# Output projection from high and low parts, and three experts' weights loaded behind it

## The chip, the cores and the metric

One core of a Trainium2 chip runs the whole kernel. The metric is the device time of one execution in microseconds (us). The engines are PE (TensorE), DVE (VectorE), ACT (ScalarE), POOL (GpSimd) and SP (SyncE, which issues most DMAs). Inputs, outputs and weights are float32.

## The reference

One layer of a streaming encoder on two chunks of rows: 528 prompt rows (16 meta rows and 512) and 32 sample rows that continue a stream with 1024 cached keys and values.

```python
h = rmsnorm(x, g_mix);  proj = h @ w_in            # 1024 -> 2560
u = a_val * sigmoid(a_gate)                         # group A, 512 channels
a_out = silu(layernorm(causal_dwconv(u_hist, conv_w, conv_b), ln_g, ln_b))
b_out = head_rmsnorm(stick_breaking(q, k_all, v_all, q_start), g_sb)   # group B, 8 heads of 64
x = x + concatenate([a_out, b_out], axis=-1) @ w_out                   # the output projection, 1024 x 1024
x = x + hier_moe(rmsnorm(x, g_ffn), ...)            # 4 groups of 8 experts, top 1 group, top 2 experts
# an expert: gu = h @ w_e_in[e] (1024 x 512); (silu(gu[:, :256]) * gu[:, 256:]) @ w_e_out[e] (256 x 1024)
y = rmsnorm(x, g_final)
```

The outputs are y of both chunks, the new keys and values, and the last 30 rows of u.

## The kernel before

The 576 columns of tokens (528, 16 of padding, 32) are five chunks: four of 128 rows and one of 64 (`ROWS`). Each engine has one list of instructions, written out by hand in its order, and semaphores tie the lists.

The stages are: input projection; attention, interleaved with the conv module; output projection, interleaved with the router; experts; end. The input projection already uses three products of rounded parts (float32r): high x high, high x low, low x high. A high part is a copy into a float32r tensor on ACT (`upper`, L1502) or DVE, a low part is a subtraction on DVE (`lower`, L1775). The v projection does so in L921, with 512 moving columns and 128 weight columns, the others in L956 with 288 moving columns.

The attention runs in steps `q` (`order`, 31 steps, one of which is the mean of the layer norm, `MEAN_AT` = 26). In a step PE makes scores, ACT takes Abs, Exp and Ln of them (`softplus_parts`, L1570 to L1574), DVE makes the softplus from it (L1869), POOL sums it over blocks of keys (L743), PE adds later keys (`reduce_later`, L1063 and L1066), ACT takes the weights (L1562), PE weighs the values (`weigh`, L1087). ACT's and DVE's lists have calls placed at given values of `q`.

`mixt` holds the 1024 inputs of the output projection as eight blocks k: 0 to 3 from the conv module (ACT, L1610, counted in `mixa_ready`), 4 to 7 from the heads (DVE, `heads_normed`, L1911 to L1913, counted in `mixb_ready`). `project(c, ks, ns)` multiplies chunk c's blocks ks into halves ns of 512 output columns, in float32; its order of blocks is `LATE` = (4, 5, 6, 7, 0, 1, 2, 3). Chunks 0 and 1 are begun while the last heads are being normed, between the transposes of k for the output (`turn_ko`). The chunk of 64 rows uses half of the array's columns for each half of the output (L1172). `res_done` counts chunks. Behind it come `residual` (DVE adds into x), `normed_h2`, `turn_h2`, `logits`, the choice of experts (`choose`), positions and the table by which POOL gathers rows.

The experts are taken in 16 pairs: `turn`, `gate_up` (L1361), `turn_act`, `down` (L1386). A w_expert_in is 2 MiB, a w_expert_out 1 MiB, 96 MiB in all. They go into 7 and 6 slots that lie over the memory of the stages before: slots 0 to 3 over `big`, 4 and 5 over `low`, one w_expert_in slot in `cw`. Expert e's w_expert_in lies in slot (2, 3, 0, 1, 4, 5, cw)[e % 7]. SP issues the loads in one list, between the stores of k, of the conv rows and of h2; a load into a used slot waits for `gu_done` or `y_done` of the pair that had it.

## Time and profile before

| | us |
|---|---|
| median of three runs (601.87 to 603.3) | 601.9 |
| the profiled execution | 601.35 |
| its span, first to last instruction | 599.6 |

| engine | busy us | share of the span |
|---|---|---|
| PE | 545.6 | 91% |
| PE weight load | 332.0 | 55% |
| DVE | 290.4 | 48% |
| ACT | 166.0 | 28% |
| POOL | 113.5 | 19% |

Busy shares are a mean over stages that have different limits, so they don't say what a stage waits for; the chain of waits, the windows and the queues of single stretches do. The core's mean granted TensorE clock is 0.972 of full speed.

### The profile page before, as it was taken

The numbers are of one execution on the slowest core, as the hardware profiler recorded it, in microseconds if no ns is written. First come the engines' busy times: TensorE is split into PE (matmuls) and PEld (weight loads), VectorE is DVE, ScalarE is ACT, GpSimd is POOL, SyncE is SP. The second block draws the span as 40 slices with busy tenths as digits, with TensorE's granted clock in tenths as the row PEclk, the third lists the DMA queues.
The fourth block names the chain that finished last, engine by engine and source line by source line (L and its number), as shares of the span: only waits on it lengthen the run. The fifth ranks groups of instructions, "written<-read, shape, count | busy, mean of one in ns | idle before, by whom it ended". The sixth has DMA issues, their size and how long they took to land.

```text
span 599.6 us, 7835 instructions
## 1 busy us (share of the span) xinstructions
PE 545.6 (91%) x3097; PEld 332.0 (55%) x3098; DVE 290.4 (48%) x496; ACT 166.0 (28%) x263; POOL 113.5 (19%) x181
## 2 busy tenths in 40 slices
PE   6999999999999898899999799999999778878993
PEld 5679999999765543444554674344443333333331
DVE  2862899998867546564455851211112110011147
ACT  4512123222766774652101111011010000000013
POOL 3100000312444240500100220221112210121003
PEclk9999999999999998899999779999999999889998
DMA  8805645301401500049743869999999999999995
GB/s 292 221 1 165 221 141 170 112 1 42 177 2 63 220 0 1 0 126 413 288 149 129 302 244 422 424 426 423 422 423 425 423 424 420 422 423 421 416 371 170
DMA packets 44188, 148.94 MB, mean 248 GB/s; under 512 B 7060, under 2 KB 23468, under 8 KB 35703
## 3 DMA queue, kind: packets, MB, share of 16 engines
q1 hardware_dynamic: 39687, 139.63, 60.1%
q0 software_dynamic: 4464, 8.80, 3.9%
q8 instruction: 25, 0.41, 0.3%
q14 instruction: 12, 0.10, 0.1%
HBM read 136.29 MB, written 19.59 MB: 260 GB/s over the span
## 4 chain that ended last, share of the span: by engine, by line
PE 64%; DMA 17%; DVE 8%; SPq 3%; ACT 3%; issue 3%; POOL 1%; DVEq 0%; POOLq 0%
PE ps L956 17%; PE ps L1361 10%; PE ps L1181 8%; DMA big<-in_w_expert_out 7%; PE ps L1386 6%; DMA low<-in_w_expert_out 5%; PE ps L921 3%; PE ps L1066 2%; SPq L599 2%; PE ps L1063 2%; DMA cw<-in_cache_v 2%; PE ps L1342 2%; DMA y_dram<-cw,low 1%; PE ps L1025 1%; PE ps L1087 1%
## 5 line engine op out<-in xcount | busy, mean ns | idle before, releaser
L1791 DVE SCALAR_TENSOR_TENSOR big<-low,cwt,big 128x590 f32<-128x590 f32 x120 | 95.1, 848 | 0.4
L2168 DVE TENSOR_TENSOR low<-low,ps 128x256 f32<-128x256 f32 x16 | 6.7, 421 | 173.7 <-ACT low L1653 173.7
L1361 PE MATMUL ps<-big,low 128*64 128x512 f32 x320 | 85.0, 593 | 3.0 <-issue 2.2
L956 PE MATMUL ps<-cw_r 128*128 128x288 f32 x256 | 73.0, 295 | 0.0
L956 PE MATMUL ps<-low_r,cw_r 128*128 128x288 f32 x256 | 72.8, 294 | 0.0
L956 PE MATMUL ps<-cw_r,big_r 128*128 128x288 f32 x256 | 72.7, 294 | 0.0
L1181 PE MATMUL ps<-cw,low 128*128 128x512 f32 x128 | 56.7, 594 | 0.2 <-DVE low L1913 0.2
L1386 PE MATMUL ps<-big,low 128*64 128x512 f32 x176 | 41.9, 618 | 14.3 <-DMA big<-in_w_expert_out 9.2
L1361 PEld LDWEIGHTS ps<-big,low 128*64 128x64 f32 x320 | 29.8, 137 | 45.4 <-issue 45.3
L956 PEld LDWEIGHTS ps<-cw_r 128*128 128x128 f32 x256 | 47.4, 188 | 0.4 <-issue 0.4
L956 PEld LDWEIGHTS ps<-cw_r,big_r 128*128 128x128 f32 x256 | 47.2, 188 | 0.0
L956 PEld LDWEIGHTS ps<-low_r,cw_r 128*128 128x128 f32 x256 | 47.2, 187 | 0.0
L1662 ACT ACTIVATE cw<-ps,low 128x1024 f32<-128x1024 f32 x16 | 17.8, 1114 | 98.1 <-PE ps L1386 98.1
L1361 PE MATMUL ps<-low 128*64 128x512 f32 x128 | 42.3, 593 | 0.7 <-issue 0.7
L1181 PEld LDWEIGHTS ps<-cw,low 128*128 128x128 f32 x128 | 23.8, 190 | 27.4 <-issue 26.8
L1653 ACT ACTIVATE low<-ps 128x256 f32<-128x256 f32 x16 | 6.1, 383 | 109.1 <-PE ps L1361 109.1
L1869 DVE SCALAR_TENSOR_TENSOR big<-ps,big 128x256 f32<-128x256 f32 (+4 forms) x30 | 19.0, 633 | 34.2 <-ACT big L1574 34.2
L1386 PEld LDWEIGHTS ps<-big,low 128*64 128x64 f32 x176 | 14.4, 141 | 34.7 <-issue 34.7
L685 POOL TENSOR_TENSOR stat<-stat,nhalf 128x1 f32<-128x1 f32 (+1 forms) x15 | 15.0, 1001 | 86.8 <-DVE stat L2012 38.7
L1361 PE MATMUL ps<-cw,low 128*64 128x512 f32 x64 | 28.2, 593 | 1.9 <-issue 1.9
L788 POOL CAST low<-low 128x1 int32<-128x1 f32 x16 | 2.9, 183 | 132.1 <-PE ps L1342 122.0
L699 POOL COPY big<-low 64x64 f32<-64x64 f32 x8 | 9.9, 1238 | 91.9 <-ACT low L1546 91.6
(281 smaller groups left out, 851.7 us busy)
## 6 DMA issues: line engine op xcount, KB each, us to landing
big<-in_w_expert_in SPq DMA_DIRECT2D x16, 2048.0 KB, 20.7
big<-in_w_expert_out SPq DMA_DIRECT2D x22, 1024.0 KB, 24.8
low<-in_w_expert_in SPq DMA_DIRECT2D x8, 2048.0 KB, 26.5
big<-in_w_in SPq DMA_DIRECT2D x20, 512.0 KB, 5.5
low<-in_w_expert_out SPq DMA_DIRECT2D x10, 1024.0 KB, 31.3
cw<-in_w_expert_in SPq DMA_DIRECT2D x4, 2048.0 KB, 28.3
big<-in_w_expert_in SPq DMA_DIRECT2D x6, 1024.0 KB, 35.5
y_dram<-big SPq DMA_DIRECT2D x9, 512.0 KB, 5.1
```

Of the source, the lines that this page charges most:

```text
L599: sp.dma_start(wi[e % WI_SLOTS][:, ks], w_ei[0, e].rearrange("(p k) n -> p k n", p=P)[:, ks]).then_inc(landed, 16)
L685: pool.tensor_tensor(t, t, nhalf[0:t.shape[0], :].broadcast_to(list(t.shape)), ALU.pow).then_inc(rstd_ready, 1)
L921: mm = pe.matmul(ps[:, 4 + c % 2, :], h[:, k, cols], wts[:, k, :], start=m == 0 and k == 0, stop=m == 2 and k == KD - 1, skip_group_check= ...
L956: return pe.matmul(ps[:, proj_bank(j) + half, 0:HALF], w[:, k, :], h[:, k, cols], start=first, stop=last, skip_group_check=True)
L1063: pe.matmul(ps[:, bank + a, P:n], nones[:, :], st["old"][:, a, c0 + P:512], start=False, stop=True, skip_group_check=True)
L1066: mm = pe.matmul(ps[:, bank + a, 0:n], ntri[:, :], el[s % 3][:, a, 0:n], start=False, stop=True, skip_group_check=True)
L1181: mm = pe.matmul(ps[0:w, 4 + 2 * (c % 2) + n, :], mixt[:, k, P * c:P * c + w], wout[:, k, 512 * n:512 * n + 512], start=k == LATE[0], stop ...
L1361: mm = pe.matmul(ps[TILE * half:TILE * half + TILE, gu_bank(g), :], xt[:, k, TILE * half:TILE * half + TILE], wi[(2 * g + half) % WI_SLOTS ...
L1386: mm = pe.matmul(ps[TILE * half:TILE * half + TILE, 4 + m, :], gact_t[:, k, TILE * half:TILE * half + TILE], wo[(2 * g + half) % WO_SLOTS] ...
L1662: act.activation(yg[b].rearrange("p (m n) -> p m n", m=2), ps[:, 4:6, :], ACT.Copy, scale=gat[b]).then_inc(yg_ready, 1)
L1791: ins = dve.scalar_tensor_tensor(conv[:, i, :], u[:, i, j:j + CW], cwt[:, i, j:j + 1], conv[:, i, :], ALU.mult, ALU.add)
L1869: dve.scalar_tensor_tensor(of_step(el[s % 3], st), scored(st), 0.0, of_step(za[s % 2], st), ALU.max, ALU.add).then_inc(el_ready, 1)
```

## The change

The output projection takes three products of rounded parts where it had one in float32. ACT makes the high parts of the eight blocks of w_out (`upper_wout`) and of the mixes (`upper_mix`), DVE the low parts (`lower_wout`, `lower_mix`), at places in their lists: five of the weight blocks in attention steps, the rest behind. The short chunk's high and low parts lie side by side as 128 weight columns (`mix4`), so each product gives the rows of the high part and of the low part, and `residual` adds both; its two halves count in `res_done` apart. The rounded parts need memory in `big`, so the slots of three experts come free only behind the projection, and some loads move in SP's list. h2t becomes two buffers of one chunk; headsum, ko and co move.

```diff
+WOUT_ORDER = (4, 5, 0, 6, 7, 1, 2, 3)
+MIX_ORDER = (4, 5, 6, 7, 0, 1, 2, 3)
+UPPER_WOUT_AT = {20: (4,), 21: (5,), 22: (0,), 26: (6, 7, 1)}
+LOWER_WOUT_AT = {21: 4, 22: 5, 23: 0, 27: 6, 28: 7, 29: 1}
...
+        wout_hi = [end_r[:, lo - 14336:lo - 13312] if lo >= 14336 else big_r[:, lo:lo + 1024]
+                   for lo in (22528, 23552, 8192, 9216, 10240, 11264, 14336, 15360)]
+        wout_lo = [cw_r[:, 1024 * k:1024 * k + 1024] for k in range(KD)]
+        mix_hi = [big_r[:, 12288 + 512 * k:12800 + 512 * k] for k in range(NI)]
+        mix_hi += [low_r[:, 4608 + COLS * i:5120 + COLS * i] for i in range(NI)]
+        mix_lo = [ht_lo[:, k, 0:512] for k in range(KD)]
+        mix4 = end_r[:, 16704 - 14336:17728 - 14336].rearrange("p (k a t) -> p k a t", k=KD, a=2)
...
             load_router()
             load_wi(2)
-            load_wi(3)
-            load_wo(0)
+            load_wo(0, (0,))
             store_small()
...
-            load_wi(0)
+            load_wi(1)
             for c in range(NC):
                 if c == 4:
-                    sp.wait_ge(res_done, NC)
-                    load_wi(4)
+                    sp.wait_ge(res_done, NC + 1)
+                    load_wi(0)
+                    load_wo(0, (1,))
+                    load_wi(3)
                 sp.wait_ge(h2_ready, c + 1)
                 sp.dma_start(h2_dram[P * c:P * c + ROWS[c], :], h2[c % 2][0:ROWS[c], :]).then_inc(h2_stored[c % 2], 16)
-                if c == 1:
-                    load_wi(1)
-                elif c == 2:
-                    load_wo(1)
+            load_wi(4)
+            load_wo(1)
             load_wi(6)
...
+                cols = slice(P * c, P * c + P)
                 for n in ns:
                     for k in ks:
-                        if n == ns[0]:
-                            ready(k)
-                        mm = pe.matmul(ps[0:w, 4 + 2 * (c % 2) + n, :], mixt[:, k, P * c:P * c + w],
-                                       wout[:, k, 512 * n:512 * n + 512], start=k == LATE[0], stop=k == LATE[-1],
-                                       skip_group_check=True)
+                        if c < 2 and n == ns[0]:
+                            pe.wait_ge(w_hi_ready, wout_at(k))
+                            pe.wait_ge(w_lo_ready, wout_at(k))
+                            pe.wait_ge(ht_hi_ready, mix_at(k))
+                            pe.wait_ge(ht_lo_ready, mix_at(k))
+                        for m, (h, w) in enumerate(((mix_hi, wout_hi), (mix_hi, wout_lo), (mix_lo, wout_hi))):
+                            mm = pe.matmul(ps[:, 4 + 2 * (c % 2) + n, :], h[k][:, cols], w[k][:, 512 * n:512 * n + 512],
+                                           start=k == LATE[0] and m == 0, stop=k == LATE[-1] and m == 2, skip_group_check=True)
...
+            def project_short():
+
+                pe.wait_ge(ht_hi_ready, NC + KD + 1)
+                pe.wait_ge(ht_lo_ready, NC + KD + 1)
+                for n in range(2):
+                    for k in LATE:
+                        for m, w in enumerate((wout_hi, wout_lo)):
+                            mm = pe.matmul(ps[:, 4 + n, :], mix4[:, k].rearrange("p a t -> p (a t)"),
+                                           w[k][:, 512 * n:512 * n + 512], start=k == LATE[0] and m == 0,
+                                           stop=k == LATE[-1] and m == 1, skip_group_check=True)
                     mm.then_inc(res_done, 1)
...
-                    pe.wait_ge(wout_loaded, 16)
-                    project(0, LATE[0:2])
+                    project(0, LATE[0:1])
             turn_ko(0)
             turn_ko(1)
             pe.wait_ge(lnv_ready, 1)
-            project(1, LATE[0:2])
+            project(1, LATE[0:1])
+            project(0, LATE[1:2])
+            project(1, LATE[1:2])
             head_sums(3)
...
+            def upper_wout(k):
+
+                if k == WOUT_ORDER[0]:
+                    act.wait_ge(wout_loaded, 16)
...
+                act.copy(wout_hi[k], wout[:, k, :]).then_inc(w_hi_ready, 1)
...
+                act.copy(mix_hi[k], mixt[:, k, 0:512]).then_inc(ht_hi_ready, 1)
...
+                for k in UPPER_WOUT_AT.get(q, ()):
+                    upper_wout(k)
+                if q == MEAN_AT + 2:
+                    upper_mix(4)
             ln_roots()
+            upper_mix(5)
             head_roots(2)
+            upper_wout(2)
+            upper_wout(3)
+            upper_mix(6)
             head_roots(3)
...
+            silu_mix(0)
+            silu_mix(1)
+            upper_mix(7)
+            silu_mix(2)
+            silu_mix(3)
+            for k in range(NI):
+                upper_mix(k)
+            act.wait_ge(mixa_ready, NI)
+            act.copy(mix4[:, :, 0, :], mixt[:, :, 512:COLS]).then_inc(ht_hi_ready, 1)
...
+                dve.tensor_tensor(wout_lo[k], wout[:, k, :], wout_hi[k].bitcast(F32), ALU.subtract).then_inc(w_lo_ready, 1)
...
+                dve.tensor_tensor(mix_lo[k], mixt[:, k, 0:512], mix_hi[k].bitcast(F32), ALU.subtract).then_inc(ht_lo_ready, 1)
...
+                if q in LOWER_WOUT_AT:
+                    lower_wout(LOWER_WOUT_AT[q])
+                if q == MEAN_AT + 3:
+                    lower_mix(4)
             variances()
+            lower_mix(5)
             pair_out(3)
             head_squares(3)
             heads_normed(2)
...
             copy_ko(1)
+            lower_mix(6)
             heads_normed(3)
             normed(2)
             normed(3)
-            for c in range(2, NC):
-                copy_ko(c)
+            lower_wout(2)
+            lower_mix(7)
+            lower_mix(0)
+            copy_ko(2)
+            lower_mix(1)
+            lower_wout(3)
+            copy_ko(3)
+            lower_mix(2)
+            lower_mix(3)
+            copy_ko(4)
             copy_co(0)
             copy_co(1)
...
                     for n in range(2):
                         cols = slice(512 * n, 512 * n + 512)
-                        dve.tensor_tensor(x[0:w, c, cols], x[0:w, c, cols], ps[w * n:w * n + w, 4 + n, :], ALU.add).then_inc(x2_ready, 1)
+                        dve.wait_ge(res_done, c + 1 + n)
+                        link(dve.tensor_tensor(x[0:w, c, cols], x[0:w, c, cols], ps[0:w, 4 + n, :], ALU.add))
+                        dve.tensor_tensor(x[0:w, c, cols], x[0:w, c, cols], ps[w:2 * w, 4 + n, :], ALU.add).then_inc(x2_ready, 1)
```

`wout_at(k)` and `mix_at(k)` are the counts that the semaphores have when block k of the given order is ready.

## Rows read from the trace of the kernel before

**Rows 1.** Slices of 15 us over the whole span: what the DMA queues moved.

```profile
GB/s 292 221 1 165 221 141 170 112 1 42 177 2 63 220 0 1 0 126 413 288 149 129 302 244 422 424 426 423 422 423 425 423 424 420 422 423 421 416 371 170
```

**Rows 2.** Chain that ended last: start us, length us, what.

```profile
455.06 40.17 DMA big<-in_w_expert_out
...
495.32 3.65 PE ps L1386 x16
...
524.85 32.23 DMA low<-in_w_expert_out
...
557.17 3.67 PE ps L1386 x16
```

**Rows 3.** Timeline of SP: start us, length us, queue, line, what.

```profile
331.19 0.33 SPq L553 DMA_DIRECT2D low<-in_w_expert_in  x1
336.50 0.51 SPq L576 DMA_DIRECT2D h_dram<-low  x1
...
350.42 0.33 SPq L553 DMA_DIRECT2D low<-in_w_expert_in  x1
...
360.69 0.80 SPq L553 DMA_DIRECT2D big<-in_w_expert_in  x2
...
373.30 0.81 SPq L553 DMA_DIRECT2D big<-in_w_expert_in  x2
```

**Rows 4.** Windows: length; busy (x) of PE, PEld, DVE, ACT, POOL; PEclk, DMA share, GB/s.

```profile
255.33:331.17 75.84, 75.59 (x271) 37.88 (x270) 40.05 (x90) 19.17 (x26) 6.54 (x15) 1.00 0.58 220
331.19:350.42 19.23, 15.60 (x139) 14.58 (x140) 15.42 (x66) 4.75 (x10) 5.81 (x6) 0.67 0.68 244
350.42:557.17 206.75, 182.68 (x907) 77.78 (x906) 33.88 (x65) 21.34 (x29) 36.66 (x74) 0.98 1.01 420
```

**Rows 5.** DMA issues of 255 to 331.1 us: KB each, median us to landing.

```profile
big<-in_w_expert_in SPq DMA_DIRECT2D x4, 2048.0 KB, 10.5
big<-in_w_expert_out SPq DMA_DIRECT2D x4, 1024.0 KB, 12.9
...
out<-big SPq DMA_DIRECT2D x4, 256.0 KB, 14.5
```

**Rows 6.** Timeline of POOL.

```profile
345.69 0.19 POOL L788 CAST low<-low 128x1 int32<-128x1 f32 x1 [10.09 <-DVE low L2116]
```

**Rows 7.** DMA issues of 331.15 to 560 us.

```profile
cw<-h_dram,low POOLq DMA_INDIRECT x16, 10.1
```

**Rows 8.** Chain that ended last, around the products of each kind.

```profile
29.93 5.59 PE ps L921 x24
...
36.16 3.93 PE ps L921 x16
...
274.82 13.74 PE ps L1181 x32
...
324.13 7.04 PE ps L1172 x32
```

**Rows 9.** Groups by line and shape: busy us, mean ns, idle before.

```profile
L1775 DVE TENSOR_TENSOR big_r<-big,cw_r 128x1024 fp32r<-128x1024 f32 x16 | 19.4, 1220 | 8.3 <-ACT cw_r L1507 8.3
...
L1507 ACT CAST cw_r<-big 128x1024 fp32r<-128x1024 f32 x16 | 16.8, 1048 | 19.3 <-PE ps L956 19.2
```

**Rows 10.** Timeline of PE.

```profile
211.09 1.56 PE L1063 MATMUL ps<-big,negs 128*128 128x384 f32 x4 [0.41 <-DVE big L1869]
...
244.74 1.32 PE L1063 MATMUL ps<-big,negs 128*128 128x256 f32 x4 [1.71 <-POOL big L743]
...
264.23 1.02 PE L1140 MATMUL ps<-big 128*128 128x512 f32 x2
```

**Rows 11.** Timeline of ACT.

```profile
234.19 1.02 ACT L1562 ACTIVATE big<-ps 128x1024 f32<-128x1024 f32 x1 [6.36 <-PE ps L1066]
```

**Rows 12.** Timeline of DVE.

```profile
239.64 4.01 DVE L1841 TENSOR_TENSOR low<-big 128x576 f32<-128x576 f32 x4
...
269.00 0.75 DVE L1913 SCALAR_TENSOR_TENSOR low<-low,vt,big 128x512 f32<-128x512 f32 x1
```

More of the change, by code:

```diff
@@ L74, in build, with sb_rounded @@
         x = sb("x", [P, NC, D])
-        def sb_rounded(name, cols):
-            with nc.sbuf_tensor(name, [P, cols], F32R) as t:
-                return t
+        def sb_rounded(name, cols, before=0):
+            with ExitStack() as own:
+                if before:
+                    own.enter_context(nc.sbuf_tensor(name + "_before", [P, before], F32))
+                return own.enter_context(nc.sbuf_tensor(name, [P, cols], F32R))
         low_r = sb_rounded("low_r", 4608 + 4096)
         low = sb("low", [P, 14256])
-        cw_r = sb_rounded("cw_r", 4608 + 1024 * HSLOTS)
+        cw_r = sb_rounded("cw_r", 8192)
         cw = sb("cw", [P, 8192])
         big_r = sb_rounded("big_r", 14336)
+        end_r = sb_rounded("end_r", 24576 - 14336, before=14336)
         big = sb("big", [P, 4 * 6144])
@@ L114, in build @@
         kt = qk[:, NI:2 * NI, :]
-        h2t = qk
+        h2t = [lowf[:, 6912 + 1024 * b:7936 + 1024 * b].rearrange("p (k t) -> p k t", k=KD) for b in range(2)]
         ckt = cw[:, 0:4096].rearrange("p (i s) -> p i s", i=NI)
@@ L162, in build @@
         otsq = part(21824, 256)
-        headsum = part(24192, P)
-        ko = [part(14336 + 512 * b, 512) for b in range(4)] + [part(22080, 512)]
-        co = [part(22592, 512), part(23104, 512)]
+        headsum = part(22080, P)
+        ko = [part(6144 + 512 * b, 512) for b in range(4)] + [part(20032, 512)]
+        co = [part(20544, 512), part(21056, 512)]
         h2 = [vflat[:, 0:1024], uflat[:, 0:1024]]
@@ L384, in build, with wout_at, mix_at @@
         lnv_ready = sem("lnv_ready")
+        def wout_at(k):
+            return WV_PARTS + 16 + WOUT_ORDER.index(k) + 1
+        def mix_at(k):
+            return NC + MIX_ORDER.index(k) + 1
         N_CONST = 16
@@ L553, in load_wi, with load_wo @@
                 sp.dma_start(wi[e % WI_SLOTS], w_ei[0, e].rearrange("(p k) n -> p k n", p=P)).then_inc(wi_loaded[e % WI_SLOTS], 16)
-            def load_wo(g):
-                for e in (2 * g, 2 * g + 1):
+            def load_wo(g, halves=(0, 1)):
+                for e in (2 * g + half for half in halves):
                     if e >= WO_SLOTS:
@@ L774, in _ @@
                 if c == 4:
-                    pool.wait_ge(res_done, NC)
+                    pool.wait_ge(res_done, NC + 1)
                     pool.memset(cw[:, 0:1024 * ROW_BUFS], 0.0).then_inc(zero_ready, 1)
@@ L1162, in project @@
             def project(c, ks, ns=(0, 1)):
-                w = ROWS[c]
-                def ready(k):
-                    if c == 0 or c == 1:
-                        pe.wait_ge(mixa_ready if k < NI else mixb_ready, k + 1 if k < NI else k - 2)
-                if w < P:
-                    for k in ks:
-                        for n in ns:
-                            mm = pe.matmul(ps[w * n:w * n + w, 4 + n, :], mixt[:, k, P * c:P * c + w],
-                                           wout[:, k, 512 * n:512 * n + 512], start=k == LATE[0], stop=k == LATE[-1],
-                                           skip_group_check=True)
-                    mm.then_inc(res_done, 1)
-                    return
+                cols = slice(P * c, P * c + P)
@@ L1319, in _ @@
             pe.wait_ge(x2_ready, 3)
-            project(4, LATE)
+            project_short()
             turn_h2(3)
@@ L1604, in _, with silu_mix @@
                     head_roots(NORM_AT.index(q - 1))
+                for k in UPPER_WOUT_AT.get(q, ()):
+                    upper_wout(k)
+                if q == MEAN_AT + 2:
+                    upper_mix(4)
             ln_roots()
+            upper_mix(5)
             head_roots(2)
+            upper_wout(2)
+            upper_wout(3)
+            upper_mix(6)
             head_roots(3)
-            for i in range(NI):
+            def silu_mix(i):
                 act.wait_ge(norm_ready, i + 1)
@@ L1616, in copy_h2t @@
                 act.wait_ge(h2_turned, c + 1)
-                act.copy(h2t[:, :, P * c:P * c + w],
+                if c >= 2:
+                    act.wait_ge(logit_done, c - 1)
+                act.copy(h2t[c % 2][:, :, 0:w],
                          ps[:, 0:2, :].rearrange("p b (k t) -> p (b k) t", t=P)[:, :, 0:w]).then_inc(h2t_ready, 1)
@@ L2207, in add_experts @@
                 w = ROWS[c]
-                dve.wait_ge(res_done, NC + c + 1)
+                dve.wait_ge(res_done, NC + 1 + c + 1)
                 dve.wait_ge(y_loaded[c], 32)
```

25 lines of the change are left out of this document (21 added, 4 removed).

## The prediction

> **What bounds the kernel now.** I read the 40 slices first. From slice 24 (360 us) to the last but one the DMA queues move 371 to 426 GB/s; between 255 and 360 us a slice moves between 126 and 413 [rows 1]. PE is near full almost everywhere, so the slices alone don't say who ends last. The chain of waits does: after 455 us it holds one piece of 40.17 us and one of 32.23 us, both transfers of w_expert_out, and the last but one pair of experts goes down at 557.17, when its weights land [rows 2]. The pair before by four went down at 495.32 [rows 2]: 61.85 us for four pairs of 6 MiB, 15.46 us a pair, while a pair whose weights had landed early costs PE 12.6 us (SP's loads that wait for gate and up of pairs 0 and 1 go at 360.69 and 373.30 [rows 3]). The windows agree: from 350.42 to 557.17 the DMA share is 1.01 at 420 GB/s, PE is idle 24 of 206.75 us [rows 4].
>
> So two limits follow each other. Up to the end of the output projection (res_done, seen by SP at 331.19) PE is full: in 255.33 to 331.17 it is busy 75.59 of 75.84 us [rows 4]. Behind it the expert weights are a stream, and the end of the kernel is the start of that stream, plus what it must still carry, plus a tail of 42.4 us (599.6 less 557.17) that the change doesn't touch. In 331.19 to 350.42 the queues moved only 244 GB/s [rows 4]. With T for the moment at which SP sees the projection done, before has T = 331.19 and the stream's end at T + 226.0.
>
> **Part 1: expert loads moved behind T.** Up to 331.1 before issued four w_expert_in of 2 MiB and four w_expert_out of 1 MiB [rows 5]: 12 of 96 MiB. The new list has experts 2 and 1's w_expert_in and expert 0's w_expert_out ahead of T, 5 MiB; experts 0 and 3's w_expert_in and expert 1's w_expert_out come behind `res_done`, and experts 2 and 3's w_expert_out, which before went behind h2 chunk 2, come behind those. Seven MiB (7.34 MB) more stand behind T. At 420 GB/s that is 17.5 us; by the pair period (15.46/6 = 2.58 us per MiB, gathers included) it is 18.0. Part is paid from a gap: in 331.19 to 350.42 the queues used 244/420 of 19.23 us, so 8.1 us lay free, and the new order fills them, as 11 MiB are issued within about 7 us of T' and then last to T' + 28 us. Net 17.5 - 8.1 = +9.4 us from T to the end of the stream. Bounds: +6.6 if only start-up goes faster still (425 GB/s and another 2 us of thin start at 350.42 saved), +12 if the stream breaks once for 2.5 us (see rival B). Everything lands in time for PE: gate and up of pair 0 want experts 0 and 1, the first load behind T'.
>
> The issues queue on SP: three loads ahead of the last h2 store. That store, issued about 5.3 us after T' (336.50 against 331.19 [rows 3]), now lies behind 5 MiB. The kernel shows what that costs: k stores of 256 KB behind 6 MiB took 14.5 us [rows 5]. 5 MiB at 2.58 us a MiB end at about T' + 14, the store at T' + 15.5. The table from which POOL gathers was ready at 345.69, T + 14.5 [rows 6], so this costs the first gather 1 us. The first gather then runs among the loads: 10.1 us is the median of 16 gathers [rows 7], while in before SP, which waits for the first one, went on at 350.42 [rows 3], 4.7 us after the table, POOL's index and issue included. PE starts pair 0 some 6 to 9 us later after T'. This costs the end nothing as long as wi 7 and 8, which wait for gate and up of pair 0 (360.69, T + 29.5 [rows 3]), come before the queued 15 MiB are through at about T' + 40: T' + 29.5 + 8 = 37.5. The cover is 2 to 3 us. The Trainium skill, "DMA: Bandwidth & Descriptors", section "Queues, rings and completion order", says that each DMA engine takes turns between its queues by packets, so a gather of POOL's queue doesn't wait for all of SP's; by it the gather would be at the short end of the range above, and by plain queueing behind 6 MiB it would be 15 us and open a gap of some 4 us.
>
> **Part 2: the projection's products.** Before, a 128x512 product in f32 is two records: 32 records take 13.74 us, 0.429 each, 0.859 a product [rows 8]. There are 64 (4 chunks, 8 k, 2 halves): 54.97 us. Now each is three products of rounded parts. Of that kind the kernel has the v projection: 24 records in 5.59 us, 0.233, and 16 in 3.93, 0.246 [rows 8]. I take 0.240: 192 x 0.240 = 46.1 us, 8.9 less (bounds 7.9 and 10.2). The short chunk was 32 records in 7.04 us [rows 8] and is now 32 products of full width: 7.7, +0.6. PE's own work shrinks by 8.2 us.
>
> **Part 3: what feeds them.** Rounding a 128x1024 weight row block costs ACT 1.05 us, the low part costs DVE 1.22 us [rows 9]; the mixes are half as wide and I put them a little over half, 0.6 and 0.68. Eight weight blocks and eight mixes each: ACT 8 x 1.05 + 8 x 0.6 = 13.2 us, DVE 8 x 1.22 + 8 x 0.68 = 15.2. Both engines are half empty in these stretches; the question is order.
>
> In the attention steps: the first rounding (step 20) stands on ACT ahead of step 21's Abs/Exp/Ln, whose DVE follower ended PE's wait at 211.09 [rows 10]: +1.05 us on the path. The next two sit in slack, and the three of step 26 in ACT's idle 6.36 us before 234.19 [rows 11]: nothing. On DVE, k=6's low part lies before step 28's softplus (+0.3) and k=7's before step 29's, which began right behind four squares (239.64 to 243.65) and kept PE, with POOL's sum, waiting to 244.74 [rows 10, 12]: +1.2 there, of which step 30, tied to ACT's later chain, takes back some 0.6. I count +2.0 for the attention (bounds +1, when DVE's slack holds, and +5, when all four that stand near the path are paid in full: 1.05 + 3 x 1.22). The row that speaks for more: the squares beside POOL's sums took 4.01 us for four [rows 12]. The Trainium skill, "SBUF — State Buffer", section "SBUF: two separate sides", has DVE operations with two SBUF inputs and POOL operations that read SBUF exclude each other for a whole instruction; by it each low part could hold a POOL sum up to 1.2 us, and the sum would be +1.2 to +2.4 worse. The rows on DVE's squares agree in kind.
>
> In the stretch behind the attention, PE now waits where it waited 0.25 us: the pair (6) products need the low part of mix 6, which is on DVE behind refine, two norms and two copies. By the durations of before DVE reaches it at 268.1 (heads_normed(3) is three operations of which the last begins at 269.00 [rows 12]; it follows half a microsecond later now), while PE, with 1.44 us per product set instead of 1.72, is through the sums of head 3 at 264.7 (before 264.23 and its 1.02 [rows 10]): 3.4 us idle. Behind it mix 7's low part comes at 273.4 against PE at 272.8, and the third and fourth k copy, now between low parts, hold the conv transposes until 277.3: 0.5 us. From there on PE is the later one and stays full, as before. Together 4.6 us of waits (bounds 1 and 8). The residual of the short chunk has two adds more, but the first two lie beside the second half's products, and the stream starts at res_done, not there: 0. h2t's two buffers and the moved headsum, ko and co change no duration I can find: 0.
>
> **The sum.** T' - T = -8.2 + 4.6 + 2.0 = -1.6 us (bounds about -8 and +5). End: -1.6 + 9.4 = +7.8 us. The profiled execution took 601.35 us (span 599.6 and 1.75 around it): 609.15. The median of the three runs is 0.55 above it: 609.7 us.
>
> **Rivals.** A. *The seven MiB are hidden* (the other side). If PE's own order of pairs, not the bytes, set the end, everything would follow T': 601.9 - 1.6 = 600.3, or 597 with T' at -5. For it: DMA was idle between 305 and 345 us in parts, slices 20 and 21 at 149 and 129 GB/s [rows 1], and nothing in them says that the seven MiB were needed early. Against: share 1.01 from 350 us on, and both long DMA pieces of the chain [rows 2]. It decides when T' comes more than 9.4 us earlier than T, or when the stream's end has slack it doesn't show. 7%.
> B. *The stream breaks once*: gather 0 late and PE's clock low after its wait (in 331.19 to 350.42 the granted clock was 0.67 [rows 4], a mean of its two levels), so pair 0's gate and up takes longer than 7.1 us and wi 7 comes at T' + 41 or later: +2 to +4, 612.5. For it: a cover of only 2 to 3 us. Against: in 350.42 to 557.17, which begins right behind that stretch, it is 0.98 [rows 4]. 15%.
> C. *Casts on the attention's path*: +5 instead of +2, and longer waits behind it: 613. For it ACT-DVE-PE rings in the chain; against, idle 6.36 us on ACT. 13%.
> D. *T' early*: 0.233 a product and hardly a wait, T' - T = -8: 603.3. For it PE's piece at 29.93 [rows 8]; against, the order of DVE, which is fixed by the list. 8%.
> My forecast 57%.
>
> **Numbers.** 609.7 us. Range 603.5 to 614: down to D, up to C, leaving out A and the two together. What a measurement tells from no change is about 0.3%, 1.8 us. Faster: half of A and a quarter of D, 0.05; same: the rest of A and half of D, 0.08; slower 0.87.
>
> **What would show it.** Right: SP issues the load after res_done within 3 us of 329.6; the queues move over 400 GB/s from there on without a hole, and PE becomes DMA-bound about pair 6 instead of 8; the last down of pair 14 starts near 565; PE idle of 3 to 4 us ahead of the k=6 products; L1181's successor at 0.24 us each. Wrong: a stream end that follows T' (A), a hole between T' + 30 and T' + 45 (B), an attention that ends 4 us or more late (C), or T' under 325 (D).

## The result, and the profile after

After takes 610.09 us, the median of six runs (606.59 to 611.75); before took 601.88 in the six beside them. Ratio 1.0132, 95% interval 1.0104 to 1.0159: 1.3% slower, +8.2 us. The forecast was 609.7 and 603.5 to 614. The profiled execution of after took 608.6 us, 1.5 under its median; its span is 606.9.

The slices of 15 us, GB/s row of after's page:

```profile
GB/s 290 217 1 188 194 154 192 72 1 89 127 2 145 134 0 1 0 245 206 95 36 145 423 424 424 424 424 422 423 419 426 424 422 420 425 420 423 415 364 162
```

Against [rows 1], three slices from 273 us on carry less (206, 95 and 36 where before has 413, 288 and 149), and the two from 334 us on are full (423 and 424 where before has 302 and 244): what was loaded early now runs behind T'.

SP's timeline of after, the five loads and stores that answer to [rows 3]:

```profile
328.07 0.34 SPq L573 DMA_DIRECT2D big<-in_w_expert_in  x1
...
333.89 0.51 SPq L597 DMA_DIRECT2D h_dram<-low  x1
...
353.92 0.33 SPq L573 DMA_DIRECT2D low<-in_w_expert_in  x1
358.56 0.80 SPq L579 DMA_DIRECT2D low<-in_w_expert_out  x2
366.51 0.81 SPq L573 DMA_DIRECT2D big<-in_w_expert_in  x2
```

T' is 328.07 (T was 331.19), and gate and up of pair 0 are seen done at 366.51, T' + 38.4 against T + 29.5. I call that moment the first release: it frees the slots into which the rest of the stream goes.

Windows of after in the columns of [rows 4] (length; busy of PE, PEld, DVE, ACT, POOL; clock; DMA share; GB/s):

```profile
254.24:328.07 73.83, 69.40 (x343) 55.48 (x342) 48.74 (x102) 25.77 (x37) 6.98 (x15) 0.98 0.35 127
328.07:353.92 25.85, 15.96 (x142) 14.71 (x140) 15.88 (x67) 4.75 (x10) 5.84 (x6) 0.67 0.97 395
353.92:366.51 12.59, 12.59 (x81) 6.41 (x82) 5.00 (x20) 0.00 (x0) 1.47 (x4) 0.73 1.00 418
366.51:380.00 13.49, 12.77 (x66) 5.83 (x66) 2.40 (x4) 1.88 (x3) 1.20 (x2) 1.00 1.01 424
380.00:563.53 183.53, 157.68 (x757) 65.87 (x757) 26.39 (x41) 19.49 (x26) 34.15 (x68) 0.99 1.01 423
```

Behind T' the queues move 395 GB/s at once, where they moved 244. There is no hole up to 563.53. The first 25.85 us are those in which PE has little to do (15.96 busy) and its granted clock is 0.67, a mean of its two levels; it is still only 0.73 in the stretch with pair 0.

The chain that ended last, after:

```profile
268.82 4.45 PE ps L1191 x12
...
274.14 2.90 PE ps L1191 x12
...
278.51 5.56 PE ps L1191 x24
...
333.89 10.64 DMA h_dram<-low
344.91 0.85 issue
345.75 8.07 DMA cw<-h_dram,low
353.87 1.97 PE ps L1364 x8
355.84 2.40 PE ps L1315 x40
358.24 8.23 PE ps L1383 x32
...
461.19 40.76 DMA big<-in_w_expert_out
...
531.50 31.92 DMA low<-in_w_expert_out
563.53 3.67 PE ps L1408 x16
```

Two things are to be seen. The two long transfers of w_expert_out from [rows 2] are there again, 40.76 and 31.92 us, and the down of pair 14 starts at 563.53 where it started at 557.17. And a new piece stands in front of pair 0: the store of the last h2 chunk took 10.64 us, the gather of its rows 8.07. The difference of the two profiled spans, 7.3 us, splits at these marks (both kernels ran once under the profiler; how far each mark moves from one execution to the next stands further down):

| from ... to | before | after | difference |
|---|---|---|---|
| start to head sums 2 (PE) | 253.40 | 254.24 | +0.8 |
| head sums 2 to T | 77.79 | 73.83 | -4.0 |
| T to the first release | 29.50 | 38.44 | +8.9 |
| first release to down of pair 14 | 196.48 | 197.02 | +0.5 |
| down of pair 14 to the end | 42.4 | 43.4 | +1.0 |

T to the first release splits again. The table for the gathers stands at T + 14.5 [rows 6] and T' + 16.6 (+2.1); from there to the gathered rows 4.7 and 9.3 us (+4.5); from there to gate and up 3.2 and 4.3 (+1.1); gate and up 7.1 and 8.3 (+1.2). The last two are PE at the low level of its clock. The rows are PE's timeline, after:

```profile
353.87 1.97 PE L1364 MATMUL ps<-ident,cw 128*128 128x128 f32 x8 [5.81 <-DMA cw<-h_dram,low]
355.77 2.47 PE L1315 MATMUL ps<-low,cw 128*64 128x16 f32 x40
358.17 8.30 PE L1383 MATMUL ps<-big,low 128*64 128x512 f32 x32
```

The bracket gives PE's idle time before the row and what ended it: 5.81 us for the gather. PE's filler products (`WARM`: multiplications of the identity that only keep PE busy) had ended by then, and turn (0) ran in 1.97 us, where before it took 1.22 right behind the filler.

### The profile page after: what moved, and what is told of

The parts are those of the page before. It is cut to its first block, busy times and chain, and to the rows that moved or that the text cites. A ratio compares the mean times of both kernels' runs of the same rounds, so it can differ in the third digit from the quotient of the medians.

```text
span 606.9 us, 8040 instructions
## 1 busy us (share of the span) xinstructions
PE 535.9 (88%) x3161; PEld 347.7 (57%) x3162; DVE 308.6 (51%) x515; ACT 178.3 (29%) x280; POOL 117.6 (19%) x181
## 4 chain that ended last, share of the span: by engine, by line
PE 59%; DMA 19%; DVE 10%; ACT 4%; SPq 4%; issue 3%; POOL 1%; DVEq 0%; POOLq 0%; ACTq 0%
PE ps L975 17%; PE ps L1383 10%; DMA big<-in_w_expert_out 7%; PE ps L1408 6%; PE ps L1191 6%; DMA low<-in_w_expert_out 5%; PE ps L940 3%; SPq L618 2%; DMA big<-y_dram 2%; PE ps L1085 2%; DMA h_dram<-low 2%; PE ps L1364 2%; DVE big L1932 2%; PE ps L1082 1%; DMA y_dram<-cw,low 1%
## 5 line engine op out<-in xcount | busy, mean ns | idle before, releaser
L704 POOL TENSOR_TENSOR stat<-stat,nhalf 128x1 f32<-128x1 f32 (+1 forms) x15 | 14.5, 972 | 82.7 <-DVE stat L2104 32.7
L1383 PEld LDWEIGHTS ps<-low 128*64 128x64 f32 x128 | 14.0, 137 | 19.0 <-issue 19.0
L1364 PEld LDWEIGHTS ps<-ident,cw 128*128 128x128 f32 x128 | 14.4, 146 | 18.2 <-issue 12.2
```

Of the source, the lines that this page charges most:

```text
L704: pool.tensor_tensor(t, t, nhalf[0:t.shape[0], :].broadcast_to(list(t.shape)), ALU.pow).then_inc(rstd_ready, 1)
L1364: mm = pe.transpose(ps[:, k // 4, P * (k % 4):P * (k % 4) + P], xg[g % ROW_BUFS][:, P * k:P * k + P], ident[:, :])
L1383: mm = pe.matmul(ps[TILE * half:TILE * half + TILE, gu_bank(g), :], xt[:, k, TILE * half:TILE * half + TILE], wi[(2 * g + half) % WI_SLOTS ...
```

## Theories

By these marks the release alone accounts for the whole loss, and by the prediction's sum the bytes alone do, +9.4. Both can't be added. *Bytes*: from T' on 15 MiB stand in front of the first release's loads instead of 8, and the stream ends at T' + 235.5 whatever PE does. *Release*: what is issued behind the first release is the same in every kernel, so the stream ends a fixed time behind it, and the release comes late because store, gather and clock suffer from the loads. *Two limits*: the end is the later of both, and both have moved by about 9 us; then taking either away must give next to nothing.

## Experiments

Each was timed beside before, in 6 or 12 executions, one of them profiled. The slowest execution of a kernel lies 2 to 7 us above its fastest, so the medians are read with the positions in the traces. A position is that of one execution, which need not be a typical one (e6's was its fastest, 602.4 us; f2's its slowest, 608.6), so moments are compared within an execution, from T' or from the release. These are the positions, in us ("down 14" is the start of the down of pair 14); "Lowest" is the least that the queues moved in any of the ten 4 us windows from T' + 12 to T' + 52, in GB/s: a low number is a hole in the stream around the release.

| kernel | median | ratio, interval | T' | release | T' to release | release to down 14 | T' to down 14 | lowest |
|---|---|---|---|---|---|---|---|---|
| before | 601.9 | | 331.19 | 360.69 | 29.5 | 196.5 | 226.0 | 74 |
| after | 610.1 | 1.0132, 1.0104-1.0159 | 328.07 | 366.51 | 38.4 | 197.0 | 235.5 | 408 |
| e1 loads moved only | 613.3 | 1.0176, 1.0131-1.0222 | 329.55 | 371.66 | 42.1 | 196.3 | 238.4 | 226 |
| e2 six MiB out | 608.1 | 1.0097, 1.0064-1.0131 | 330.7 | 368.13 | 37.4 | 196.2 | 233.6 | 152 |
| e3 expert 4 out | 611.6 | 1.0140, 1.0104-1.0175 | 330.75 | 372.56 | 41.8 | 195.9 | 237.7 | 163 |
| e4 h2 store first | 612.9 | 1.0169, 1.0135-1.0202 | 330.91 | 369.91 | 39.0 | 197.9 | 236.9 | 397 |
| e5 filler longer | 610.2 | 1.0124, 1.0094-1.0155 | 330.73 | 368.55 | 37.8 | 198.6 | 236.5 | 365 |
| e6 = e2 and e5 | 605.7 | 1.0055, 1.0033-1.0077 | 327.0 | 362.10 | 35.1 | 195.9 | 231.0 | 189 |
| e7 casts in slack | 611.2 | 1.0146, 1.0120-1.0172 | 327.74 | 369.95 | 42.2 | 196.4 | 238.6 | 250 |
| e8 all small mends | 608.6 | 1.0103, 1.0075-1.0130 | 327.31 | 366.58 | 39.3 | 196.0 | 235.3 | 317 |
| f1 before, table later | 603.5 | 1.0020, 0.9996-1.0045 | 330.63 | 359.87 | 29.2 | 198.8 | 228.1 | 72 |
| f2 = e2, table later | 606.7 | 1.0077, 1.0049-1.0106 | 330.8 | 365.67 | 34.9 | 198.8 | 233.6 | 193 |
| f3 = f2, gather alone | 605.8 | 1.0056, 1.0033-1.0080 | 330.9 | 363.56 | 32.7 | 199.9 | 232.6 | 159 |
| f4 = e8, table later | 611.3 | 1.0140, 1.0103-1.0176 | 329.70 | 368.84 | 39.1 | 197.8 | 236.9 | 340 |

Where SP issued nothing at T' (e2, e6, f2, f3), T' is taken from PE, which reaches the filler products behind the projection 0.8 us after T' in the kernels that have both.

**e1, the loads alone.** The kernel before with the SP hunk of the change and nothing else:

```diff
-            load_wi(3)
-            load_wo(0)
+            load_wo(0, (0,))
...
-                    load_wi(4)
+                    load_wi(0)
+                    load_wo(0, (1,))
+                    load_wi(3)
```

> The kernel before with the new order of SP's loads alone (12 MiB ahead of the projection's end become 5), its projection untouched. Theory 'bytes': the projection still ends at T = 331.2, 15 MiB must pass from there before the load that waits for pair 0, so the stream ends at T + 235.5 as in the changed kernel, not T + 226.0: +9.5 us, 611.4. Rival 'PE sets the end, the loads are hidden': 601.9, no change. Rival 'the order of the stores decides': the last h2 store stands behind 5 MiB, pair 0 ends its gate and up at T + 38.4 instead of T + 29.5: +8.9, nearly the same time, to be told apart by the two runs that follow.

613.3 us: the loads alone cost 10.6 us by the ratio, where 9.5 were expected. After's median is 3 us lower, but the intervals overlap, and 2.9 us of the difference of the two traces lie behind T' (down 14 at T' + 238.4 and T' + 235.5), where the projection has no part. So it isn't shown that the new projection gives anything back. It saves 3.1 to 4.0 us from the head sums to T' (77.79 in e1 as in before, 73.8 to 74.7 in the eight executions with the changed code up to T'), and loses part of that in the attention. The last h2 store of e1 took 11.71 us and its first gather 9.88, PE was idle 9.54 us and ran gate and up in 9.60 us. So the loads delay the release in the old kernel too, without the new products.

**e2 and e3, fewer bytes.** e2 never loads experts 0 and 3's w_expert_in and experts 1 and 3's w_expert_out, e3 leaves out expert 4's w_expert_in; the products read the other expert of the pair, so that part of y is another.

```diff
+WI_LEFT = (0, 3)
+WO_LEFT = (1, 3)
...
+                if e in WI_LEFT:
+                    return
```

> The changed kernel, but the loads of experts 0 and 3's w_expert_in and 1 and 3's w_expert_out are left out, and their matmuls read the weights of the other expert of the pair: 6 MiB less behind the projection's end. Theory 'bytes, then the first release': 9 MiB are through at about T' + 25, so the stream must wait for gate and up of pair 0, which without congestion comes at T' + 29.5 as before; the end follows the projection: 3.1 us under before, 598.8 (597 to 600). Rival 'bytes alone, however few': 6 x 2.5 = 15 us under the changed kernel, 595. Rival 'bytes are not the limit': 610, unchanged.

> The changed kernel without the 2 MiB load of expert 4's w_expert_in (its matmuls read expert 5's), which stands behind the last h2 store: the store and the table come when they did. Theory 'bytes': the stream has 2 MiB less; the cover between the end of the queued loads (about T' + 42) and the release by pair 0 (T' + 38.4) is 3 to 4 us, so the end comes 3 to 5 us earlier: 606. Rival 'release by pair 0 decides': 610, no change.

Both missed: 608.1 where 598.8 was expected, 611.6 where 606 was. Six MiB (6.29 MB) are 14.9 us of stream at 423 GB/s, and the median fell by 2. Two MiB gave nothing. That rules out *bytes* alone. In e3's windows (columns as above) the queues thin out twice, to 224 and to 227 GB/s, ahead of the release at 372.56 and around it, and are full behind it:

```profile
330.75:354.00 23.25, 16.19 (x141) 14.87 (x139) 15.81 (x67) 4.75 (x10) 5.87 (x6) 0.71 0.96 392
354.00:362.00 8.00, 3.60 (x40) 3.27 (x40) 1.23 (x1) 0.00 (x0) 0.00 (x0) 0.54 0.65 224
362.00:370.00 8.00, 8.00 (x35) 2.89 (x34) 3.77 (x19) 0.00 (x0) 1.47 (x4) 0.61 0.96 378
370.00:374.00 4.00, 3.89 (x22) 1.62 (x18) 0.49 (x2) 0.39 (x1) 0.18 (x1) 1.00 0.74 227
374.00:568.49 194.49, 171.16 (x813) 71.50 (x813) 28.28 (x44) 20.98 (x28) 35.13 (x69) 0.98 1.01 421
```

**e4 and e5, an earlier release.** e4 issues the last h2 chunk's store behind one load instead of three, e5 keeps PE at work with 36 filler products instead of 12 until the gather lands.

```diff
                     load_wi(0)
-                    load_wo(0, (1,))
-                    load_wi(3)
...
+            load_wo(0, (1,))
+            load_wi(3)
             load_wi(4)
```

```diff
-WARM = 12
+WARM = 36
```

> The changed kernel with the last h2 store of SP's list behind only one load (expert 0's) instead of three; the other two follow it. The store lands at about T' + 8 instead of T' + 16.6, the gather goes with the table at T' + 14.5, pair 0 is 2 us earlier. Theory 'bytes': nothing is gained, 610 (609 to 611), a hole of under 1 us in the queues ahead of the store. Rival 'release by pair 0 decides': 2 us less, 608.

> The changed kernel with 36 instead of 12 matmuls of the identity ahead of pair 0, so that PE stays busy while the first gather runs and pair 0's transposes, gate table and gate and up go at the higher clock: pair 0's release about 3 us earlier (1.0 + 1.0 + 1.2 us by the rows at either level). Theory 'two limits that lie level, bytes just behind the release': the 15 MiB still end at about T' + 38, so at most 1 to 2 us are gained: 609 (607.5 to 610). Rival 'the release alone decides': 3 us less, 607. Rival 'neither': 610.

Neither gained. In e4 the table stood at T' + 15.0 instead of 16.6, but the gather (9.13 us) and gate and up (9.38) took it back. In e5 turn (0) took 1.09 us and gate and up 7.09, as at the full clock before, and the release came at T' + 37.8, the earliest of all kernels that carry the whole 96 MiB in the new order. The stream didn't follow: it ended 198.6 us behind the release, 2.4 more than in e1 to e3, and T' + 236.5, with no window under 365 GB/s. That speaks against *release* alone. e5's windows, up to its release, and behind it:

```profile
330.73:368.55 37.82, 31.23 (x270) 25.35 (x269) 20.80 (x87) 4.75 (x10) 7.33 (x10) 0.82 0.97 394
368.55:374.00 5.45, 4.73 (x26) 2.39 (x28) 1.98 (x3) 0.39 (x1) 1.19 (x2) 1.00 1.02 428
374.00:567.18 193.18, 170.90 (x798) 70.87 (x795) 26.91 (x42) 20.99 (x28) 34.02 (x68) 0.96 1.01 423
```

**e6, both.** The edits of e2 and e5 together.

> The kernel of e2 (experts 0 and 3's w_expert_in and 1 and 3's w_expert_out left out, matmuls read the other expert's) with 36 instead of 12 matmuls of the identity ahead of pair 0. In e2 the queues had a hole ahead of the release, so there the release decides. Theory 'the release decides where bytes are few': pair 0's turn, gate table and gate and up cost 1.0 + 1.0 + 2.3 us less, the end comes 4 us earlier: 604 (603 to 605.5), with the stream's end 196 us behind the release as in all runs so far. Rival 'the clock in this stretch costs nothing at the end': 608.1, no change.

605.7, just above its range, and 4.4 under after, with intervals that don't meet. From e2 to e6 the release moved by 2.3 us (T' + 37.4 to T' + 35.1) and down 14 by 2.6. Its stream ends 195.9 us behind its release. The seven kernels with a hole of 317 GB/s or less around an undisturbed pair 0 (before, e1, e2, e3, e6, e7, e8) end 195.9 to 196.5 us behind the release; the three without one (after, e4, e5) end later behind it and between T' + 235.5 and 236.9. Two limits fit all ten: the later of release + 196.2 and, where 15 MiB stand behind T', about T' + 236 (earlier where fewer bytes do). The second number rests on three executions that differ by 1.4 us.

The windows from T' to down 14 say the same in bytes; one line each of before, after, e2 and e6:

```profile
331.19:557.17 225.98, 198.28 (x1044) 92.36 (x1044) 49.29 (x131) 26.09 (x39) 42.47 (x80) 0.95 0.98 405
328.07:563.53 235.46, 199.00 (x1043) 92.82 (x1042) 49.67 (x132) 26.12 (x39) 42.65 (x80) 0.94 1.01 420
330.70:564.29 233.59, 203.88 (x1043) 94.27 (x1042) 49.81 (x132) 26.12 (x39) 42.66 (x80) 0.93 0.96 397
327.00:558.02 231.02, 206.75 (x1092) 98.47 (x1090) 49.71 (x132) 26.12 (x39) 42.45 (x80) 0.94 0.97 401
```

Length times GB/s gives 91.5 MB for before, 98.9 for after, 92.7 for e2, 92.6 for e6. At 423 GB/s, the pace of after from 380 us on, these take 216, 234, 219 and 219 us. What is left of each window is queue time that was not used: 9.7 us in before, 1.7 in after, 14.4 in e2, 12.0 in e6; by the same reckoning 4.5 in e1 and 2.8 in e5. So e2's 15 us fewer of transfers came back as 13 us more of unused time ahead of the release's loads.

**e7 and e8, can the change be mended?** e7 moves roundings of w_out's blocks into slack of ACT and DVE; e8 adds DVE's order (low part of mix 6 ahead of two norms and two copies), 30 filler products and 1.5 MiB issued ahead of T'.

```diff
-UPPER_WOUT_AT = {20: (4,), 21: (5,), 22: (0,), 26: (6, 7, 1)}
-LOWER_WOUT_AT = {21: 4, 22: 5, 23: 0, 27: 6, 28: 7, 29: 1}
+UPPER_WOUT_AT = {22: (4, 5), 26: (0, 6, 7, 1)}
+LOWER_WOUT_AT = {22: (4, 5), 26: (0, 6), 29: (7, 1)}
```

> The changed kernel with the attention's casts moved into idle stretches: high parts of w_out blocks 4 and 5 in step 22, of 0, 6, 7 and 1 in step 26; low parts of 4 and 5 in step 22, of 0 and 6 in step 26, of 7 and 1 in step 29. PE's waits before steps 21, 29 and 30's sums fall back (1.15 to 0.4, 2.92 to 1.7, 1.18 to 0). Theory 'casts on the chain cost 1.6 to 2.5 us, and the end follows the projection's end one for one': 607.9 (607 to 609). Rival 'the attention hides them': 610.

> The changed kernel with e7's placement, the low part of mix 6 directly behind refine and of mix 7 directly behind normed(2) on DVE, the k copies 2 and 3 earlier, 30 matmuls of the identity ahead of pair 0, and 1.5 MiB (half of expert 3's w_expert_in, half of expert 2's w_expert_out) loaded ahead of the projection's end into memory that is free there. T' some 4 us earlier (2.2 from the attention, 1 to 2 from the wait for mix 6), the bytes behind it 3.75 us less and the release 3 us earlier: 603 (601 to 605.5), still not under the kernel before. Rival 'release and bytes can't be gained together': 606.

Both missed. In e7 the first two of PE's waits fell as expected, to 0.40 and 1.72 us, but the third grew from 1.18 to 2.40. Its attention is 52.8 us long instead of 53.5, and its release came at T' + 42.2 (idle 7.79 us, gate and up 9.61 us), so nothing arrived at the end: 611.2. e8's better order of DVE split PE's one wait of 3.98 us into 1.46 and 2.11: 0.4 us won. Its release decides (196.0), and 1.5 MiB fewer behind T' are worth nothing then. 608.6 can't be told from after's 610.1.

**f1 to f4, the release by a shorter path on PE.** The sums of the gate table (1.48 us on PE) move behind gate and up of pair 0. f1 does it to before, f2 to e6 with 24 filler products, f4 to e8. f3 is f2 with expert 2's w_expert_out issued only when the first gather has landed.

```diff
             turn(0)
-            gate_table()
             for g in range(PAIRS - 1):
                 gate_up(g)
+                if g == 0:
+                    gate_table()
...
                 act.wait_ge(gu_done, g + 1)
+                if g == 0:
+                    act.wait_ge(gates_summed, 1)
```

The second piece is ACT's silu of pair 0, which now waits for the sums too. POOL's, DVE's and SP's lists change with it: the third gather and DVE's `further_tiles` go ahead of the gates, and SP no longer waits for the gates before it loads experts 4 and 5's w_expert_out.

> Kernel before with PE's sums of the gate table (1.48 us, 40 records) behind gate and up of pair 0 instead of ahead of it; silu(0) waits for them, POOL's third gather goes ahead of the gates, SP takes experts 4 and 5's w_expert_out as soon as the gate entries are there. Theory of two limits: before's stream ends at its first release (SP's load behind gate and up of pair 0) + 196.0 to 196.5 us, and by bytes it could end near T + 218. So the release 1.5 us earlier after T (T + 28.0) brings the end 1.5 us earlier: 600.3 against 601.8, ratio 0.9975. Rival, bytes alone: the same 96 MiB behind the same T end at the same time, 601.8. Second rival: gate and up of pair 1 comes no earlier than before, so the second release holds the stream: same.

> Kernel after without the loads of 6 MiB (experts 0 and 3's w_expert_in, experts 1 and 3's w_expert_out), 24 instead of 12 filler products, and the sums of the gate table behind gate and up of pair 0. With 36 filler products the same kernel took 605.7 us, its first release was at T' + 35.1, of which 1.7 us were filler products that outlasted the gather. Release decides: T' + 32, stream's end at release + 196.0, 602.6 us. Bytes decide (with 6 MiB less they allow T' + 219): nothing would change, 605.7.

> As the run before it, and expert 2's w_expert_out is issued only once the first gather has landed, so that behind T' there stand two w_expert_in and the h2 store as in the kernel before. If the expert loads in flight make the gather slow (7.1 us from its issue there, 3.6 in the kernel before), it lands within 4 to 5 us of its issue and the release comes 2 to 3 us earlier again: T' + 29 to 30, 600 us, which is the new projection with none of the cost of its loads. If the gather is slow for another reason, 602.6 as the run before.

> All 96 MiB, the kernel with all the small mends (608.6 us, release T' + 39.3, end at release + 196.0 and T' + 235.3), and the sums of the gate table behind gate and up of pair 0. Release 1.5 to 2.5 us earlier, T' + 37.3. But by bytes the stream ends at T' + 235.5 at the earliest, less 1.5 MiB issued early (-4.2): T' + 231.3. Two limits: release decides by little, end at T' + 233.3, 606.8. Bytes alone: no change, 608.6. Release alone, as in the kernel before, would also be 606.8; the hole in front of the release tells whether bytes had anything to do.

All missed (f4's 611.3 by 4.5 us), and f1 shows why. PE's timeline of f1 around pair 0, the window of 5 us in which its clock was at the low level, and that of the hole behind it:

```profile
352.75 7.09 PE L1361 MATMUL ps<-big,low 128*64 128x512 f32 x32 [1.41 <-DVE low L2166]
359.64 1.46 PE L1293 MATMUL ps<-low,cw 128*64 128x16 f32 x40
...
363.38 0.44 PE L1371 MATMUL ps<-ident,low 128*128 128x128 f32 x2 [1.26 <-DVE low L2171]
364.54 6.65 PE L1386 MATMUL ps<-big,low 128*64 128x512 f32 x16 [0.72 <-DVE low L2177]
```

```profile
365.00:370.00 5.00, 5.00 (x14) 1.58 (x12) 0.42 (x1) 0.00 (x0) 0.00 (x0) 0.50 1.02 432
375.00:380.00 5.00, 4.43 (x26) 1.86 (x22) 0.95 (x3) 0.39 (x1) 0.18 (x1) 1.00 0.87 297
```

The table had been cover: DVE copies the turned rows in that time, and without it PE waits 1.41 us for the copy. The release came 0.3 us earlier after T, not 1.5. Then pair 0's activation came later too, and PE waits 1.26 us more. A row of ACT in before and one in f1 name a cause for that:

```profile
345.67 1.28 ACT L1653 ACT_TABLE_LOAD   x1
```

```profile
361.20 1.28 ACT L1656 ACT_TABLE_LOAD   x1 [16.03 <-PE ps L1293]
```

The load of the activation's function table (1.28 us) ran in ACT's idle time in before. In f1 it stands behind the added wait for the sums, between them and the silu at 362.49; in f2 and f3 it stands at 367.02 and 364.89 in the same way. So this second wait comes from where ACT's new wait stands, not from the order on PE; no run moves the table load back to test it. Behind these waits the granted clock fell to 0.50, and down of pair 0 took 6.65 us where it took 3.65. The next slots came free 4.8 us late (378.09 against 373.30), a hole of 297 GB/s opened at 375 and the stream ended at T + 228.1. f2, f3 and f4 carry the same fault (down of pair 0 in 5.33 to 5.35 us), so their medians don't test the release. f3 against f2 still tells one thing: with 1 MiB less beside it, the time from the table to the landed gather fell from 8.5 to 6.4 us. The release came 2.2 us earlier after T'. The gather gave under 1 us of that, as PE's filler products ran on until 354.0, and 1.3 came from gate and up at the full clock (7.09 us for 8.43). In the median it is 1 us, inside the intervals.

No kernel here beats before. What remains open is whether the new projection without any load cost would: e6 and f3, with six MiB less, still end 3 to 4 us behind before, their releases at T' + 35.1 and 32.7 against 29.5.

## Why the prediction was right, point by point, and where it wasn't

*Products.* Taken at 0.240 us, 24 of them run in 5.56 and 5.57 us: 0.232. 192 take 44.5 us, 10.4 less than before where I had 8.9. 0.233 was the value of [rows 8] that I set aside.

*Waits behind the attention.* 3.4 us expected ahead of the k = 6 products at 268.1, 3.98 measured at 268.82; turn of the conv rows begins at 277.46 (277.3). What the step left out is the clock behind the wait: the 12 products at 268.82 took 4.45 us, 0.37 each, the 24 at 278.51 0.232 each. That is 1.7 us more.

*Casts in the attention.* +2.0 expected. From the same PE instruction (201.43 before, 200.74 after) to the head sums it is 51.97 and 53.50 us: +1.5, at granted clocks of 0.93 and 0.97; against e1, which ran it at 1.00 in 50.37, it is +3.1. PE's waits, after:

```profile
211.15 1.56 PE L1082 MATMUL ps<-big,negs 128*128 128x384 f32 x4 [1.15 <-DVE big L1932]
...
246.08 1.13 PE L1082 MATMUL ps<-big,negs 128*128 128x256 f32 x4 [2.92 <-DVE big L1932]
...
250.27 1.53 PE L1082 MATMUL ps<-big,negs 128*128 128x384 f32 x4 [1.18 <-DVE big L1932]
...
268.82 0.77 PE L1191 MATMUL ps<-end_r,low_r 128*128 128x512 f32 x1 [3.98 <-DVE low_r L1986]
```

211.15 waits 1.15 where [rows 10] have 0.41 (+0.7 for the 1.05 expected), 246.08 waits 2.92 where they have 1.71 (+1.2, as expected). 250.27 has no such wait in before, but 1.69 us of it in e1, so it isn't added by the casts. The three waits together are 1.45 us longer than in e1. DVE's and POOL's rows of after beside the second, and last the POOL copy of before that answers to the one at 247.06:

```profile
243.75 1.41 DVE L1981 TENSOR_TENSOR cw_r<-cw,end_r 128x1024 fp32r<-128x1024 f32 x1
...
245.95 2.25 DVE L1981 TENSOR_TENSOR cw_r<-cw,end_r 128x1024 fp32r<-128x1024 f32 x1
```

```profile
245.70 1.41 POOL L741 TENSOR_TENSOR big<-big,low 128x576 f32<-128x576 f32 x1
247.06 1.39 POOL L761 COPY big<-big 128x256 f32<-128x256 f32 x1
```

```profile
245.92 0.40 POOL L742 COPY big<-big 128x256 f32<-128x256 f32 x1
```

The low part that began 0.25 us behind a POOL sum took 2.25 us, one beside other POOL rows 1.41, the six others 1.22. It ended 1.1 us behind the POOL sum's end at 247.1, as if it had stood still until then. The POOL copy that began in the meantime took 1.39 us instead of 0.40 and ended 0.25 us behind the low part. The Trainium skill, "SBUF — State Buffer", section "SBUF: two separate sides", has the two exclude each other for a whole instruction; this trace agrees, and in both directions: the later of the two stood, once DVE and once POOL.

*T' - T.* -1.6 expected, -3.1 between the profiles, of which 0.7 is only an earlier start of that execution (the same instruction at 200.74 and 201.43). The sizes missed were 1.5 us of products and 0.5 of casts, less 1.7 of cold products; the 0.5 that is left I can't assign. But -3.1 is one draw. Up to T' the code of after also runs in e2 to e6, f2 and f3: T' is 327.0, 328.07 and six times 330.7 to 330.9, 330.0 in the mean. The code of before also runs in e1 and f1: 331.19, 329.55 and 330.63, 330.5 in the mean. So T' - T is nearer -0.5 than -3.1, and not clear of the scatter. That it came out at more than the forecast gain in the profiled pair is luck; over these executions the change hardly shortens the way to T'.

*The tail.* Put at 42.4 us and untouched, it is 43.4 in after's profile. It is 42.4 to 44.2 in the fourteen traces whatever the kernel, so the forecast gave a fixed value to something that scatters by more than 1 us.

*T' to the end of the stream.* +9.4 expected, 235.46 - 225.98 = +9.5 measured. The number and, in the profiled execution, its reason hold: only 1.7 us of queue time went unused there. But it is half of the account. The sum knew the bytes alone and put the release aside as "costs the end nothing", with a cover of 2 to 3 us. The release itself was foreseen at T' + 37.5 and came at 38.4, but the cover was about 1 us in the profiled execution and none in e1, e3, e7 and e8, where the release came between T' + 39.3 and 42.2. e7 has the same code behind T', so rival B, the broken stream, is probably part of this kernel in some of its executions; only one of them was profiled. In e1 and e7 the stream ended at T' + 238.4 and T' + 238.6, 3 us beyond the sum. A median 0.4 us from the forecast is closer than these terms deserve, and in part luck. What the sum put at nothing shows in e2: with 6 MiB fewer and the release at T' + 29.5 it would have taken 599 us; the release came at T' + 37.4, and it took 608.

*The seven MiB.* 17.5 us of transfers less 8.1 of a gap that they fill. By the windows of before and after it is 98.9 - 91.5 = 7.4 MB more, 17.5 us at 423 GB/s, less 9.7 - 1.7 = 8.0 us of unused time. Both terms hold. The other price, 2.58 us a MiB from four pairs in 61.85 us, was wrong: the loads run ahead of the pairs, between those two downs SP's list holds 22 MiB and not 24, and the stretch also holds gathers and scatters, which the change doesn't add. It didn't enter the sum, only the place of the store.

*Store and gather.* T' + 15.5 expected for the store, 16.6 for the table that waits on it. The gather was put at 10.1 us at most with 15 as the price of plain queueing; it took 8.07 in after, 9.88 in e1 and 9.13 in e4. The Trainium skill, "DMA: Bandwidth & Descriptors", section "Queues, rings and completion order", has each DMA engine take turns between queues by packets; the trace agrees: SP had issued 11 MiB (11.5 MB) by 336 us, which at the 395 GB/s of that window last until 357, and the gather issued at 345.75 was there at 353.8.

*PE bound by DMA from pair 6.* Wrong: PE keeps its own pace of 12.6 us a pair up to the down of pair 8 at 469.52; the first wait of over 1 us for a transfer stands before the down of pair 9 (2.40 us), as in before (2.71). More bytes early don't bring the moment forward, since the whole stream moved with T' and the release.

## What to carry to other kernels

Where a stream refills slots that compute frees, as here, its end has two limits, the bytes from the start and the first free slot; a change that moves loads moves both, and taking one away shows nothing while the other stands level with it. Before a short step is moved off a path, look for what runs in its shadow on the other engines: here 1.48 us of PE work covered a copy of 1.23 us, and a wait added ahead of the silu took a table load of 1.28 us out of ACT's idle time. And a wait on PE cost more than its length here: the 12 products behind the one of 3.98 us took 1.7 us more than at the full clock. Last, before a difference of 1 to 3 us between two profiles is explained, look at the same stretch in every trace that runs the same code: T' alone moved by 3.9 us.

## What the runs showed that I had not expected

PE's granted clock falls inside the attention too, at places that differ between executions. The same 222 PE instructions, in before and in e1 (windows, columns as above):

```profile
201.43:253.40 51.97, 47.38 (x222) 22.77 (x223) 25.76 (x37) 33.81 (x49) 18.02 (x19) 0.93 0.03 11
```

```profile
201.39:251.76 50.37, 44.14 (x222) 21.52 (x222) 25.74 (x37) 33.70 (x49) 18.00 (x19) 1.00 0.03 12
```

At 1.00 the stretch is 50.37 us long and PE busy 44.14, at 0.93 it is 51.97 and 47.38. That alone is 1.6 us between two executions of identical work (e1 changes nothing here). Together with gate and up of pair 0, which took 7.1 us at the full clock and 8.3 to 9.8 behind a wait for the gather, it is of the size of the scatter between after's runs (606.6 to 611.8). The mean granted clock, known for every execution, goes the same way: before took 599.5 us at 0.977 and 605.8 at 0.965, f3's twelve go from 602.7 us at 0.970 to 608.7 at 0.958. That speaks for the clock as the cause, but doesn't prove it, since PE's waits lower it too and only the profiled executions show where. It is why small mends could only be judged from positions in the trace.
